# A transformer mixer cut into 19 slots of dense and attention work, and feed-forwards that begin by token tiles

**Profile.** How to read it: one execution, slowest core, us unless ns; L and a number is a source line. 1 busy time by engine, 2 the same in 40 slices (tenths; PEclk the granted TensorE clock), 3 DMA queues, 4 the chain that set the end, 5 groups by cost and what they waited for, 6 DMA issues and landing times.

```text
span 3163.3 us, 47403 instructions
## 1 busy us (share of the span) xinstructions
PE 2805.0 (89%) x18618; PEld 2574.4 (81%) x18618; DVE 1680.1 (53%) x1862; ACT 1300.9 (41%) x1653; POOL 194.9 (6%) x330
## 2 busy tenths in 40 slices
PE   4977997869979988899998869989978989988899
PEld 3756986649979988798898748989978989988798
DVE  5566454655454466544545445454465454466444
ACT  3334334343333455433434334343344443454433
POOL 1111001120010011100000000000000000011000
PEclk9868998669989989899999769999989999998899
DMA  6455563536555543355454225545545545544353
GB/s 235 156 185 172 178 209 114 201 103 232 184 186 194 186 127 128 131 187 176 166 186 159 88 67 173 186 157 184 184 140 170 187 155 191 186 126 135 112 188 126
DMA packets 349016, 517.83 MB, mean 164 GB/s; under 512 B 9510, under 2 KB 303127, under 8 KB 341719
## 3 DMA queue, kind: packets, MB, share of 16 engines
q1 hardware_dynamic: 342320, 501.81, 47.5%
q0 software_dynamic: 3888, 11.16, 1.1%
q10 hardware_dynamic: 2678, 3.13, 0.3%
HBM read 514.22 MB, written 1.84 MB: 163 GB/s over the span
## 4 chain that ended last, share of the span: by engine, by line
PE 78%; DVE 9%; ACT 5%; issue 3%; DMA 2%; POOL 1%; ACTq 1%; DVEq 0%; POOLq 0%; SPq 0%
PE B L463 17%; PE B L464 17%; PE B L465 17%; PE Y L463 7%; PE Y L465 7%; PE Y L464 7%; DVE h_lo L1474 2%; ACT junk L1013 1%; ACT w_hi L1002 1%; DVE M L1537 1%; DVE tmp L1443 1%; DVE x L1446 1%; ACT h_hi L1040 1%; DVE w_lo L1415 1%; PE Y L538 1%
## 5 line engine op out<-in xcount | busy, mean ns | idle before, releaser
L1415 DVE TENSOR_TENSOR w_lo<-raw,w_hi 128x2048 fp32r<-128x2048 f32 (+1 forms) x425 | 965.7, 2276 | 679.8 <-ACT w_hi L1002 679.4
L463 PE MATMUL B<-h_hi,w_hi 128*128 128x256 f32 x4096 | 1172.1, 286 | 31.2 <-DVE h_lo L1474 19.6
L464 PE MATMUL B<-h_lo,w_hi 128*128 128x256 f32 x4096 | 1168.3, 285 | 0.0
L465 PE MATMUL B<-h_hi,w_lo 128*128 128x256 f32 x4096 | 1167.5, 285 | 0.0
L1002 ACT ACTIVATE w_hi<-raw 128x2048 fp32r<-128x2048 f32 (+1 forms) x425 | 804.7, 1900 | 687.0 <-PE B L465 598.3
L463 PEld LDWEIGHTS B<-h_hi,w_hi 128*128 128x128 f32 x4096 | 791.0, 193 | 42.3 <-issue 31.8
L464 PEld LDWEIGHTS B<-h_lo,w_hi 128*128 128x128 f32 x4096 | 788.2, 192 | 3.7
L465 PEld LDWEIGHTS B<-h_hi,w_lo 128*128 128x128 f32 x4096 | 789.2, 193 | 0.0
L463 PE MATMUL Y<-w_hi,a_hi 128*128 128x512 f32 (+1 forms) x810 | 318.3, 393 | 2.7 <-DVE w_lo L1415 2.7
L465 PE MATMUL Y<-w_hi,a_lo 128*128 128x512 f32 (+1 forms) x810 | 317.4, 392 | 0.0
L464 PE MATMUL Y<-w_lo,a_hi 128*128 128x512 f32 (+1 forms) x810 | 316.7, 391 | 0.0
(11 more groups left out here) (256 smaller groups left out, 2853.4 us busy)
## 6 DMA issues: line engine op xcount, KB each, us to landing
raw<-in_ffn_w_in SPq DMA_DIRECT2D x176, 1024.0 KB, 5.0
raw<-in_ffn_w_out SPq DMA_DIRECT2D x88, 1024.0 KB, 5.0
raw<-in_w_ada SPq DMA_DIRECT2D x56, 1024.0 KB, 5.0
raw<-in_w_gate_up SPq DMA_DIRECT2D x44, 1024.0 KB, 5.1
raw<-in_hgrn_w_in SPq DMA_DIRECT2D x32, 1024.0 KB, 5.4
raw<-in_w_down SPq DMA_DIRECT2D x22, 1024.0 KB, 5.1
raw<-in_w_in SPq DMA_DIRECT2D x14, 1024.0 KB, 5.7
raw<-in_diff_w_in SPq DMA_DIRECT2D x12, 1024.0 KB, 5.1
```

The costliest lines, as they stand in the source:

```text
L463: pe.matmul(o, lh, rh, start=first, stop=False)
L464: pe.matmul(o, lh, rl, start=False, stop=False)
L465: return pe.matmul(o, ll, rh, start=False, stop=last)
L1415: dve.tensor_tensor(w_lo[s][:, 0:n], raw[st.r % RING][:, 0:n], w_hi[s][:, 0:n].bitcast(F32), ALU.subtract).then_inc(unit_split, st.step("" ...
```

**Old kernel.**

- time, median of 3 runs: 3165.96 us (3165.26 to 3168.82)
- profiled execution: 3164.99 us, span 3163.3 us
- mean granted TensorE clock: 0.910 of full
- TensorE matmul busy: 2805.0 us (89%), 18618 instructions
- VectorE busy: 1680.1 us (53%)
- ScalarE busy: 1300.9 us (41%)
- read from memory: 514.22 MB, 163 GB/s over the span
- chain that ended last: TensorE 78%, VectorE 9%, ScalarE 5%, issue 3%, DMA 2%

**Reference program.**

```python
def hybrid_mixer(h, ...):                      # S = 256 tokens, D = 1024, run in each of 2 layers
    q_f, k_f, v_f, f_logit, q_m, k_m, v_m, c_q, c_kv, k_r = jnp.split(h @ w_in, split_points, axis=-1)
    F = jnp.cumsum(log_sigmoid(f_logit + b_forget), axis=1)
    o_f = dense_causal_attention(q_f, k_f, v_f, F)          # "fox", 4 heads of 64
    o_m = moba_attention(q_m, k_m, v_m, t5_table)           # "moba", 4 heads of 64
    q_lat = rmsnorm(c_q, g_q_lat) @ w_uq                    # "mla", 8 heads of 64 + 32 (rotated)
    kv = rmsnorm(c_kv, g_kv_lat) @ w_ukv
    o_c = dense_causal_attention(q_c, k_c, v_c)
    o = concat([rmsnorm(o_f, g_a), rmsnorm(o_m, g_b), rmsnorm(o_c, g_c)])
    return o @ w_out

def first_block(...):
    for l in range(2):
        shift_a, scale_a, gate_a, shift_f, scale_f, gate_f = split(c_act @ w_ada[l] + b_ada[l], 6)
        h = rmsnorm(x, g_mix_pre[l]) * (1 + scale_a) + shift_a
        x = x + gate_a * rmsnorm(hybrid_mixer(h, ...), g_mix_post[l])
        h = rmsnorm(x, g_ffn_pre[l]) * (1 + scale_f) + shift_f
        x = x + gate_f * rmsnorm(swiglu(h, w_gate_up[l], w_down[l]), g_ffn_post[l])
```

**Patch.** The mixer's heads are worked in the order fox, mla, moba, both token tiles of a head together. They form a chain of 19 slots: a slot does a dense piece, the scores of head s, the turn (transposes) of head s-2 and the values of head s-3. The weight units get an order of their own. The q, k and v projections of moba and the first output unit lie in the slots; the group norms run by kind. At a boundary, the split of the next unit stands between the two tiles; a feed-forward's first gate and up are computed one token tile at a time, and their product is transposed.

```diff
+MIX_LOADS = ("c_q", "c_kv", "v_f", "m0", "q_f", "m1", "uq", "m2", "ukv0", "ukv1", "k_f", "q_m", "k_m", "m3", "v_m", "m4",
+             "out0", "m5", "m6", "out2", "m7", "out3", "m8", "m9", "m10", "m11", "m12", "m13", "m14", "m15", "out1")
...
             def ffn(p, between=0, last_columns=None):
-                whole_input(p)
-                stationary(B[0], f"{p}.first.gate", p)
-                stationary(B[1], f"{p}.first.up")
+                first_pair(p, ((by_tokens(B[0], CH), f"{p}.first.gate"), (by_tokens(B[1], CH), f"{p}.first.up")))
                 st.r += between and 1
                 pe.wait_ge(scalar_step, st.at(f"{p}.first.silu"))
                 stationary(B[0], f"{p}.second.gate")
+                pe.wait_ge(vector_step, st.at(f"{p}.first.mul"))
+                for c in range(2):
+                    for t in range(NT):
+                        mm = pe.transpose(B[2][:, c * S + t * P:c * S + t * P + P],
+                                          tmp[:, 2 * S + t * CH + c * P:2 * S + t * CH + c * P + P], ident[:, :])
...
+                def dense(s):                  # TensorE, mixer
+                    if s in (0, 2, 6):
+                        e = {0: "q_m", 2: "k_m", 6: "v_m"}[s]
+                        units[e] = take(e)
+                    if s == 0:
+                        pe.wait_ge(vector_step, st.at("M.ukv0.ev"))
+                        stationary_half(B[4], units["q_m"], 0)
+                    elif s == 1:
+                        stationary_half(B[4], units["q_m"], 1, "q_m")
...
+                    elif s in (3, 5, 7, 9):
+                        turn_latents(s // 2 - 1)
+                    elif s == 10:
+                        pe.wait_ge(vector_step, st.at("M.k_m.ev"))
+                        turn_group("fox")
+                    elif s == 11:
...
+                        ada_reduce(1, columns=4, rows=(6, 7))
+                    elif s == 13:
...
+                        out_unit(units["out0"], 0, 0)
+                    elif s == 15:
+                        out_unit(units["out0"], 0, 1).then_inc(unit_multiplied, st.step("M.out0", unit_multiplied))
+                    elif s == 17:
+                        pe.wait_ge(vector_step, st.at("M.m15"))
+                        turn_group("mla")
+
+                for s in range(19):
+                    dense(s)
+                    if s < 16:
+                        scores(s)
+                    if 2 <= s < 18:
+                        turn(s - 2)
+                    if s >= 3:
+                        values(s - 3)
+                units["out2"] = take("out2")
+                pe.wait_ge(vector_step, st.at("M.oh.mla"))
+                for t in range(NT):
+                    mm = out_unit(units["out2"], 2, t)
+                mm.then_inc(unit_multiplied, st.step("M.out2", unit_multiplied))
+                pe.wait_ge(vector_step, st.at("M.ob3"))
+                ada_reduce(2, columns=3, rows=(0, 1))
+                turn_group("moba")
...
             def boundary(done, p, n=0, factor=1.0, lead=0):        # VectorE; ScalarE's alike
...
+                    if lead and t == 0:
+                        lo(lead)
                     if p and t == 0:
                         pre(p, 0)
...
                     to_h(p, 1)
-                if lead:
-                    lo(lead)
...
             def mixer1():                      # VectorE
+                for s in range(19):
+                    if s < 16:
+                        maxima(s)
+                    if s == 0:
+                        lo_of("k_m")
+                    elif s == 1:
+                        mac_of(3)
+                    elif s == 2:
+                        lo_of("v_m")
+                    elif s == 3:
+                        move_keys(0)
+                        mac_of(4)
...
+                    elif s == 13:
+                        mac_of(8)
+                        mac_of(9)
...
+                    elif s == 18:
+                        group_to_h("mla")
+                        outputs(3)
+                mac_of(14)
+                mac_of(15)
+                normed("moba")
+                lo_of("out1")
+                group_to_h("moba")
```

More of the change, by code:

```diff
@@ L344, in other, with tiles_of, group_banks @@
             return LAYERS - 1 - l
[L346 to L350, removed]
+        def tiles_of(v, t):
+            return v[:, t * P:t * P + (t + 1) * P]
+        def group_banks(kind):
+            return {"fox": (5,), "mla": (0, 1), "moba": (2,)}[kind]
         @block.sync
@@ L680, in mixer1 @@
[L680 to L695, removed]
+                stationary_half(B[0], q_f, 1, "q_f")
@@ new lines, in mixer1, with scores @@
+                pe.wait_ge(scalar_step, st.at("M.uq.ev"))
+                at("ukv1")
+                moving([[(B[5], 512)], [(B[1], 512)]], "M.ukv1", 512, a_hi[:, 2:3, :], a_lo[:, 2:3, :], 1, 512)
+                pe.wait_ge(scalar_step, st.at("M.FQ"))
+                running_sums(1, fb)
+                pe.wait_ge(vector_step, st.at("M.uq.ev1"))
+                at("k_f")
+                stationary(B[3], "M.k_f")
+                def scores(j):
+                    kind, h = HEADS[j]
+                    if j >= 2:
+                        pe.wait_ge(vector_step, st.at(f"M.m{j - 2}"))
+                    if j == 0:
+                        pe.wait_ge(vector_step, st.at("M.ukv1.ev"))
+                        pe.wait_ge(vector_step, st.at("M.k_f.ev"))
+                        pe.wait_ge(scalar_step, st.at("M.FK"))
+                    if kind == "mla" and h % 2 == 0:
+                        pe.wait_ge(scalar_step, st.at(f"M.cq{h // 2}"))
+                        pe.wait_ge(vector_step, st.at(f"M.ck{h // 2}"))
+                    if j == 12:
+                        pe.wait_ge(scalar_step, st.at("M.q_m.ev"))
+                        pe.wait_ge(vector_step, st.at("M.k_m.ev"))
+                    for t in range(NT):
+                        o, qs, w = tiles_of(B[j % 2], t), slice(t * P, t * P + P), (t + 1) * P
@@ L714, in values @@
[L714 to L736, removed]
@@ L751, in mixer1, with turn @@
[L751 to L757, removed]
+                    mm.then_inc(tensor_step, st.step(f"M.s{j}"))
+                def turn(j):
+                    pe.wait_ge(scalar_step, st.at(f"M.e{j}"))
+                    if j:
+                        pe.wait_ge(scalar_step, st.at(f"M.pT{j - 1}"))
+                    for b in range(3):
+                        mm = pe.transpose(B[2][:, b * P:b * P + P], ssb[:, j % 3, b * P:b * P + P], ident[:, :])
+                    mm.then_inc(tensor_step, st.step(f"M.t{j}"))
@@ new lines, in values @@
+                def values(j):
+                    kind, h = HEADS[j]
+                    pe.wait_ge(scalar_step, st.at(f"M.pT{j}"))
+                    if j % 4 == 0 and j:
+                        pe.wait_ge(vector_step, st.at(f"M.ob{j // 4 - 1}"))
+                    if j == 12:
+                        pe.wait_ge(scalar_step, st.at("M.v_m.ev"))
+                    v, c = (vc, h) if kind == "mla" else (vfm, h + 4 * (kind == "moba"))
+                    for t in range(NT):
+                        for k in range(t + 1):
+                            mm = pe.matmul(B[3][:, t * CH + (j % 4) * HD:t * CH + (j % 4) * HD + HD],
+                                           pT[:, j % 2, (t + k) * P:(t + k) * P + P], v[:, k, c * HD:c * HD + HD],
+                                           start=k == 0, stop=k == t)
+                    mm.then_inc(tensor_step, st.step(f"M.o{j}"))
@@ new lines, in turn_latents @@
+                def turn_latents(g):
+                    if g == 0:
+                        pe.wait_ge(gpsimd_step, st.at("M.rope"))
+                        pe.wait_ge(scalar_step, st.at("M.FK"))
+                    else:
+                        pe.wait_ge(scalar_step, st.at(f"M.cq{g - 1}"))
+                        pe.wait_ge(vector_step, st.at(f"M.ck{g - 1}"))
+                    for src, b, e in ((qlat, 6, "q"), (klat, 7, "k")):
+                        for h in range(2):
+                            for t in range(NT):
+                                mm = pe.transpose(B[b][0:MLA_QK, h * S + t * P:h * S + t * P + P], src[:, t, 2 * g + h, :], ident[:, :])
+                        mm.then_inc(tensor_step, st.step(f"M.ct{e}{g}"))
@@ new lines, in turn_group @@
+                def turn_group(kind):
+                    n, a, b = GROUPS[kind]
+                    pe.wait_ge(vector_step, st.at(f"M.on.{kind}"))
+                    for k in range(a // P, b // P):
+                        for t in range(NT):
+                            c = (k % 2) * S + t * P
+                            mm = pe.transpose(B[group_banks(kind)[(k - a // P) // 2]][:, c:c + P], osb[:, t, k * P:k * P + P], ident[:, :])
+                    mm.then_inc(tensor_step, st.step(f"M.oT.{kind}"))
@@ new lines, in mixer1, with ready @@
+                pe.wait_ge(vector_step, st.at("M.ob3"))
```

(190 more changed lines are left out.)

331 lines of the change are left out of this document (150 added, 181 removed).

**Predicted.** VectorE was taken to pace the mixer's heads, and TensorE to wait for the second token tile at feed-forward entries. Mixers -43 us and entries -30 us sum to -73: 3093 us, 8 in 10 between 3050 and 3138.

**Effect.** Run time went down by 3.0%.

The changed kernel takes 3069.91 us (median of four runs, 3066.93 to 3074.82) against 3166.86 us: a ratio of 0.9695, with a 95% interval of 0.9678 to 0.9712. That is 97 us less.

What follows compares the result with a forecast made beforehand.

Steps and rivals of the forecast that it cites:

- Ahead of the heads: First block's mixer, before the heads: three projections of 48 matmuls move into slots, -16.6 us; less hiding work, +5 us.
- The heads: First block's mixer: 19 slots at 4.3 us, set by VectorE's work, take 82 us against 75, so +7.
- The end of the mixer: Tail of 47 us shrinks to about 30 as two group norms and part of the output product enter slots: -17.
- The entries of the feed-forwards: Ten feed-forward entries: first tile's 24 matmuls fill TensorE's wait for the second token tile; 3 us each, -30 us.
- That the moved split of the next unit costs nothing: At the feed-forward entries: the moved split of the next chunk falls into an idle gap of VectorE and costs nothing.
- The way to the other side: Mixer slots: clock stays low, slots take 7 us, each mixer 29 us slower, about 3194 us; slower by over 0.2%: 0.05.
- The sum: Whole kernel: about -22 us per mixer, twice, -43 us, and -30 us from the entries: -73 us, 3093 us.

**Why the prediction was right in direction and near in time.**

**The main cause.** The changed kernel is 97 us faster, and 60 of them come from the first block's mixer: with the mixer changed alone the kernel took 3108.30 us, 60 us less than before, and with the feed-forwards' entries changed alone 3131.41, 37 us less. In the mixer, work that stood by itself ahead of the heads, in a pause among them and behind them now stands between the steps of one chain. In the first mixer the stretch ahead of the heads (first normed input to VectorE's first reduction for a head) lost 12.6 us, the heads (first to last reduction) 6.6, and the end (last reduction to first use of the product) 10.8.

The largest single part is the pause that is gone. Before, VectorE's reductions stood for 16.3 us in the middle of the first mixer's heads (13.4 in the second mixer's), while the modulation was reduced and the mla heads transposed. Outside the pause the 16 heads took 55.8 us; with the three projections taken out of the slots again they took 59.4, with VectorE busy for about the same time (41.2 and 39.4 us). So it is the pause that the heads lost, and no gain shows from working the two token tiles of a head together, though that was not measured by itself. A break of three slots put back into the new chain cost 18.6 us per mixer. That shows that a stop is dear, but it is not the price of the old pause: in that run the transposes went pair by pair (9.7 us against 5.1), and 24 dense matmuls, 4.8 us, stood ahead of the next head's scores.

Two smaller parts were each measured by undoing them. The three projections in the slots, with two of their splits and one modulation step, are worth about 6 us per mixer: with them ahead of the heads the kernel took 12.3 us more. The fox norm with the first output unit is worth 5 us per mixer: with them behind the heads it took 10.1 us more, on the kernel that also rounds the last output unit later.

**Ahead of the heads** it was said that three projections of 48 matmuls leave (-16.6 us) and that 5 us come back because less work hides the chain of latents and gates. The net of -11.6 came out as -12.6. The two sizes were both a little too large: with the projections put back there (two splits and one modulation step came along) the stretch was 14.7 us longer, and 2.0 longer than before.

**The heads** are the step that failed: 19 slots at 4.3 us, 82 us against 75, +7. The slots were sized rightly: from the first head's reduction to the last one's, fifteen slots take 65.5 us, 4.4 each. But the last three of the 19 slots start no head; they belong to the end, where the prediction counted them a second time. Also, the 75 us included the pause of 16.3 us, which the change takes away; the prediction has no term for it, and so held a gain for a loss. From first to last reduction 72.1 us became 65.5: -6.6 in place of +7.

**The end of the mixer** was to shrink by 17 us, and shrank by 10.8 (50.2 to 39.4). The mechanism was right, the size too large, because of a wait that it did not hold: ScalarE stands 11.16 us at the load of the last output unit, and the last head's weights and the mla group queue behind it. With the rounding of that unit two slots later the end was 33.8 us, 16.4 less than before, and the kernel took 3051.52 us.

**The entries of the feed-forwards** were sized at 3 us each, -30 us. The eight later ones gave 2.5 to 3.9 us. With the entries alone the first two gave 5.6 and 4.8, and the second block's mixer named "diff", which the sum did not hold, 4.7; why that one gains stays open. The accounting of one entry holds: the first matmul comes 4.1 us earlier, the second tile's eight transposes (1.04 us) and four added ones (0.60 us) come behind it, and 2.6 us are left at the last feed-forward.

**That the moved split of the next unit costs nothing** was wrong: it makes the first tile's normed input 0.9 us later (5.69 us behind the post norm's start at the last feed-forward, 4.79 before). It fits VectorE's own gap, but it holds up GpSimd, which computes the pre norm's statistic in that gap. GpSimd's timeline at the last feed-forward's entry, kernel before, and then the changed kernel's, with VectorE's beside it:

```profile
2955.89 0.19 POOL L1966 TENSOR_SCALAR stat<-stat 128x1 f32<-128x1 f32 x1 [3.95 <-ACT junk L1013]
```

```profile
2860.84 1.06 POOL L2173 TENSOR_SCALAR stat<-stat 128x1 f32<-128x1 f32 x1 [4.00 <-ACT junk L1116]
```

```profile
2859.55 2.29 DVE L1551 TENSOR_TENSOR w_lo<-raw,w_hi 128x2048 fp32r<-128x2048 f32 x1
2862.57 0.88 DVE L1558 TENSOR_SCALAR xn<-x,stat 128x512 f32<-128x512 f32 x2 [0.73 <-POOL stat L2176]
```

The operation on one column takes 1.06 us in place of 0.19, here and at ten other boundaries. It ends at 2861.90, just behind the split's end at 2861.84, and the normed input follows at 2862.57. The Trainium skill, page "SBUF — State Buffer", section "SBUF: two separate sides", says that a VectorE operation with two SBUF inputs and a GpSimd operation that reads SBUF share one port pair, and that the one that starts second blocks until the first is done. By that rule, the trace agrees: the split reads two SBUF tensors, started first, and the 0.19 us became 1.06.

**The way to the other side**, a low clock in the slots and slots of 7 us, did not come: the heads ran at a granted clock of 0.94 (0.63 before) and a slot took 4.4 us. Where the projections were taken out again the clock fell to 0.83 and the heads were still shorter, 59.4 us against 65.5.

**The sum** of -73 us was 24 too small. Per mixer, -22 was forecast and -29.3 and -27.0 measured. In the first mixer the heads were off by 13.6 us and the end by 6.2 the other way, so that the forecast came as near as it did owes something to luck. The entries' change gave 7 more than said.

**What to carry to other kernels.**

When small dependent steps form a chain across engines, look for the place where it runs empty before looking at how long its steps are: here a pause of 13 to 16 us per pass weighed more than 144 matmuls moved into the slots, which were worth about 6. Count a pipeline's slots between the same two marks before and after, and put its filling and draining slots on one side only. In an engine that works in order, put a step that waits for a load behind whatever is already due, and ask which earlier consumer frees that load's buffer.

**What the runs showed of the hardware.**

A tiny GpSimd operation on the critical chain is stretched when VectorE subtracts two SBUF tensors beside it: the 64 statistics at the boundaries took 263 ns on average before and 485 ns after, 16.8 against 31.0 us in all, with no change to their code. With the entries and boundaries changed alone they took 487 ns, with the mixer changed alone 266. The second block's mixer named "pool", which got no entry by tokens at its own start, took 77.1 us against 76.0 (77.3 with the entries and boundaries alone, 76.1 with the mixer alone); that the statistic is the reason there is only argued.

In the run with the break put back, TensorE worked without a gap and at a granted clock of 1.00 from 117.7 to 130.4 us. In the 20 us from 130.0 it stood 3.48 us for ScalarE and 0.78 us ahead of each of three groups of transposes, and the granted clock was 0.57. Yet among the new chains, in one trace of each, a higher clock bought little: from first to last reduction the first mixer took 65.5 us at 0.94, 64.2 at 1.00 (the last output unit rounded later), and 59.4 at 0.83, there with three projections fewer to do.
